# Channel sums in free columns of chunk banks, two VectorE operands in PSUM, and one weight panel's low halves on VectorE

## The diff under test

The low halves of panel 2 move from GpSimd to VectorE, between the first and the second of three copies (`keep_raw`). The channel sums (mean) and the square sums (variance) go into columns 256 to 511 of the bank whose chunk has just been formed, behind that chunk; the square sums come one chunk later than before. The product of input gate and convolved input is written to PSUM for six of eight channel chunks, and the product with the square root reads it there; the other two chunks follow after the first scan. The reciprocal of the standard deviation is written to PSUM and read from there. The first GA chunk waits for 13 instead of 15 gate sigmoids.

```diff
--- before.py
+++ after.py
@@ -139,7 +139,7 @@
 
 SPLIT = list(range(1, NMIX))
 
-POOL_LO = list(range(2, K_YB + 1)) + [K_WOUT + 2, K_WOUT + 3]
+POOL_LO = list(range(3, K_YB + 1)) + [K_WOUT + 2, K_WOUT + 3]
 DVE_LO = [k for k in SPLIT if k not in POOL_LO]
 HI_SLOT, MIX_SLOT = SEG, 2 * SEG
 
@@ -147,6 +147,8 @@
 GFIN_SLOT = 8
 HALVED = 2
 LRU_BANKS = 6
+IN_PSUM = 6
+MEAN_AFTER, SQUARES_AFTER = 2 * (K_GB + 2), 2 * (K_YA + 1)
 WLO_PARTS = 2
 
 
@@ -318,11 +320,11 @@
         pe_lru = sem("pe_lru")
         act_lru = sem("act_lru")
         dve_lru = sem("dve_lru")
+        dve_in = sem("dve_in")
         dve_cmul = sem("dve_cmul")
         dve_conv = sem("dve_conv")
         dve_tap = sem("dve_tap")
         dve_rtap = sem("dve_rtap")
-        pe_sum = sem("pe_sum")
         dve_cent = sem("dve_cent")
         dve_chunks = sem("dve_chunks")
         gp_chunks = sem("gp_chunks")
@@ -577,7 +579,7 @@
                 if k in (K_YB - 1, K_YB):
                     load_unit(2 * LOW + k - K_YB + 1)
                 if k == K_YB + 1:
-                    sp.wait_ge(pe_sum, 2)
+                    sp.wait_ge(pe_chunk, KC + SQUARES_AFTER + 1)
                     load_unit(2 * LOW + 2)
                 if k == K_WOUT - 1:
                     load_unit(2 * LOW + 3)
@@ -739,7 +741,7 @@
                 if k % 2 and k > 3:
                     act.wait_ge(dve_cmul, k // 2 * 2 - 2)
                 if k == 1:
-                    act.wait_ge(dve_raw, 4)
+                    act.wait_ge(dve_raw, 2)
                 for j in range(2):
                     c = k // 2 * 2 + j
                     act.wait_ge(pe_chunk, KC + 2 * k + j + 1)
@@ -872,20 +874,20 @@
             take_gb(0)
             weight_hi(K_YA)
             take_gb(1)
-            act.wait_ge(pe_sum, 1)
-            act.activation(lnw[:, 0, :], ps[:, 2, 0:T], ACT.Copy, scale=1.0 / D).then_inc(act_mean, 1)
+            act.wait_ge(pe_chunk, KC + MEAN_AFTER + 1)
+            act.activation(lnw[:, 0, :], ps[:, MEAN_AFTER % 4, T:2 * T], ACT.Copy, scale=1.0 / D).then_inc(act_mean, 1)
             weight_hi(K_YA + 1)
             take_gb(2)
             for h, half in enumerate(C_HALVES):
-                act.wait_ge(dve_lru, 4 + h)
+                act.wait_ge(dve_lru, 3 + h)
                 act.activation(bufA_r[:, half, 0:T], chunks(state)[:, half, :], ACT.Copy).then_inc(act_split, 1)
             for h, half in enumerate(C_HALVES):
                 act.wait_ge(dve_cent, h + 1)
                 act.activation(bufB[:, half, :], cpad[:, half, CONVW - 1:], ACT.Square).then_inc(act_sq, 1)
             weight_hi(K_YA + 2)
             take_gb(3)
-            act.wait_ge(pe_sum, 2)
-            act.activation(lnw[:, 2, :], ps[:, 5, 0:T], ACT.Sqrt, scale=1.0 / D, bias=stat[:, 20:21]).then_inc(act_sq, 1)
+            act.wait_ge(pe_chunk, KC + SQUARES_AFTER + 1)
+            act.activation(lnw[:, 2, :], ps[:, SQUARES_AFTER % 4, T:2 * T], ACT.Sqrt, scale=1.0 / D, bias=stat[:, 20:21]).then_inc(act_sq, 1)
             weight_hi(K_YA + 3)
             take_ya(0)
             weight_hi(K_YB)
@@ -1062,11 +1064,16 @@
                 v.tensor_tensor(uT_pair(u_lo, b), uT_pair(u_full, b), uT_pair(u_hi, b).bitcast(F32), ALU.subtract
                                 ).then_inc(dve_split, 1)
 
-            for half, hi_sem, lo_sem in ((0, act_whi_early, dve_wlo_early), (1, act_whi, dve_wlo)):
+            def lo_half(k, half):
                 cols = slice(half * PANEL // 2, (half + 1) * PANEL // 2)
-                v.wait_ge(hi_sem, 1)
-                v.tensor_tensor(ring_r[:, MIX_SLOT + 1, cols], ring[:, MIX_SLOT + 1, cols],
-                                ring_r[:, HI_SLOT + 1, cols].bitcast(F32), ALU.subtract).then_inc(lo_sem, 1)
+                v.tensor_tensor(ring_r[:, MIX_SLOT + k, cols], ring[:, MIX_SLOT + k, cols],
+                                ring_r[:, HI_SLOT + k, cols].bitcast(F32), ALU.subtract
+                                ).then_inc((dve_wlo_early, dve_wlo)[half], 1)
+
+            v.wait_ge(act_whi_early, 1)
+            lo_half(1, 0)
+            v.wait_ge(act_whi, 1)
+            lo_half(1, 1)
             v.wait_ge(pe_par, 1)
             v.tensor_copy(par[:, :, :].rearrange("p k r -> p (k r)"), par_ps).then_inc(par_ready, 1)
             v.wait_ge(par_ready, 1)
@@ -1081,8 +1088,12 @@
             for c in range(2):
                 v.wait_ge(pe_chunk, KC + c + 1)
                 v.tensor_tensor(cpad[:, c, CONVW - 1:], ps[:, c, 0:T], lnw[:, 0, :], ALU.mult).then_inc(dve_first, 1)
-            for b in range(3):
-                keep_raw(b)
+            keep_raw(0)
+            v.wait_ge(act_whi, 2)
+            lo_half(2, 0)
+            lo_half(2, 1)
+            keep_raw(1)
+            keep_raw(2)
             v.wait_ge(act_lexp, 1)
             link(v.tensor_scalar(lru_ps[:, 2, :], lru_ps[:, 1, :], 2.0, None, ALU.add))
             link(v.reciprocal(lsc[:, 2, :], lru_ps[:, 2, :]))
@@ -1138,7 +1149,10 @@
             def input_gate():
                 v.wait_ge(act_lru, 2 * KC)
                 v.wait_ge(dve_conv4, KC)
-                v.tensor_tensor(bufD[:, :, :], bufD[:, :, :], bufB[:, :, :], ALU.mult).then_inc(dve_lru, 1)
+                v.tensor_tensor(chunks(state)[:, 0:IN_PSUM, :], bufD[:, 0:IN_PSUM, :], bufB[:, 0:IN_PSUM, :], ALU.mult
+                                ).then_inc(dve_in, 1)
+                v.tensor_tensor(bufD[:, IN_PSUM:, :], bufD[:, IN_PSUM:, :], bufB[:, IN_PSUM:, :], ALU.mult
+                                ).then_inc(dve_lru, 1)
 
             def decay_gate():
                 v.wait_ge(act_lru, 4 * KC + 1)
@@ -1157,18 +1171,24 @@
                                18: lambda: rnn_conv(3)})
             conformer_conv(3, {9: input_gate, 22: decay_gate})
 
-            v.wait_ge(dve_conv, KC)
             v.wait_ge(act_lru, 4 * KC + 2)
-            v.tensor_tensor(chunks(state), bufD[:, :, :], bufA[:, :, 0:T], ALU.mult).then_inc(dve_lru, 1)
-            v.wait_ge(dve_lru, 3)
-
+            v.wait_ge(dve_in, 1)
+            inputs = chunks(state)
+            v.tensor_tensor(inputs[:, 0:IN_PSUM, :], inputs[:, 0:IN_PSUM, :], bufA[:, 0:IN_PSUM, 0:T], ALU.mult
+                            ).then_inc(dve_in, 1)
+            v.wait_ge(dve_lru, 2)
             v.wait_ge(act_evac, 5 * KC)
             for h, half in enumerate(C_HALVES):
+                if h == 1:
+                    v.wait_ge(dve_conv, KC)
+                    v.tensor_tensor(inputs[:, IN_PSUM:, :], bufD[:, IN_PSUM:, :], bufA[:, IN_PSUM:, 0:T], ALU.mult
+                                    ).then_inc(dve_in, 1)
                 cols = slice(h * D, (h + 1) * D)
+                v.wait_ge(dve_in, 2 + h)
                 v.tensor_tensor_scan(state[:, cols], bufC[:, half, :].rearrange("p a b -> p (a b)"), state[:, cols],
                                      0.0, ALU.mult, ALU.add).then_inc(dve_scan, 1)
                 v.wait_ge(dve_scan, h + 1)
-                v.tensor_tensor(chunks(state)[:, half, :], bufG[:, half, :], chunks(state)[:, half, :], ALU.mult
+                v.tensor_tensor(inputs[:, half, :], bufG[:, half, :], inputs[:, half, :], ALU.mult
                                 ).then_inc(dve_lru, 1)
 
             centred = cpad[:, :, CONVW - 1:]
@@ -1186,9 +1206,9 @@
             v.wait_ge(dve_squares, 2)
             v.tensor_tensor(bufB[:, 0:2, :], bufB[:, 0:2, :], bufB[:, 4:6, :], ALU.add).then_inc(dve_chunks, 1)
             v.wait_ge(act_sq, 3)
-            link(v.reciprocal(lnw[:, 0, :], lnw[:, 2, :]))
+            link(v.reciprocal(ps[:, 6, 0:T], lnw[:, 2, :]))
             for half in C_HALVES:
-                v.tensor_tensor(centred[:, half, :], centred[:, half, :], bcast(lnw[:, 0:1, :], 1, KC // 2), ALU.mult
+                v.tensor_tensor(centred[:, half, :], centred[:, half, :], bcast(ps[:, 6:7, 0:T], 1, KC // 2), ALU.mult
                                 ).then_inc(dve_norm, 1)
             for h, half in enumerate(C_HALVES):
                 operand_lo(4 + h, bufC_r[:, half, :], bufC[:, half, :], cpad_r[:, half, 0:T])
@@ -1530,14 +1550,14 @@
             def wait_low_half(k, c):
 
                 if k not in POOL_LO:
-                    if k == DVE_LO[0] and c == 0:
-                        pe.wait_ge(dve_wlo_early, 1)
-                    elif c == (KC // 2 if k == DVE_LO[0] else 0):
+                    if k in DVE_LO[:2] and c == 0:
+                        pe.wait_ge(dve_wlo_early, DVE_LO.index(k) + 1)
+                    elif c == (KC // 2 if k in DVE_LO[:2] else 0):
                         pe.wait_ge(dve_wlo, DVE_LO.index(k) + 1)
                 elif c % (KC // WLO_PARTS) == 0:
                     pe.wait_ge(gp_wlo, WLO_PARTS * POOL_LO.index(k) + c // (KC // WLO_PARTS) + 1)
 
-            def split_panel(k, x_hi, x_lo, before, operand=None):
+            def split_panel(k, x_hi, x_lo, before, operand=None, after=None):
 
                 w_hi, w_lo = slot_kn(ring_r, HI_SLOT + k % SEG), slot_kn(ring_r, MIX_SLOT + k % SEG)
 
```

(47 more changed lines are left out.)

## The computation

```python
def token_mixer(u, ...):
    z = u @ w_in                                   # 1024 x 6144
    u_rnn, u_gelu, c_val, c_gate, z_ga, z_gb = split(z)
    h = rg_lru(causal_depthwise_conv(u_rnn, rnn_conv_w, rnn_conv_b), ...)
    y_a = (h * gelu(u_gelu)) @ w_rnn_out
    c = c_val * sigmoid(c_gate)
    c = causal_depthwise_conv(c, conf_conv_w, conf_conv_b)      # 31 taps
    c = silu(layer_norm(c, conf_ln_g, conf_ln_b))
    y_b = c @ w_conf_out
    mixed = sigmoid(z_ga) * y_a + sigmoid(z_gb) * y_b
    return mixed @ w_out

def rg_lru(x, w_r, b_r, w_i, b_i, a_param):
    r, i = sigmoid(block_diag(x, w_r, b_r)), sigmoid(block_diag(x, w_i, b_i))
    a = exp(LRU_C * r * log_sigmoid(a_param))
    bx = sqrt(1 - a * a) * (i * x)
    return scan(h[t] = a[t] * h[t - 1] + bx[t])
```

## Where the time went without the edit

| what | value |
|---|---|
| median of three runs | 445.84 us |
| the profiled execution, its own time | 442.92 us |
| its span in the profile | 440.1 us |
| PE busy | 416.6 us (95%) |
| DVE busy | 236.5 us (54%) |
| ACT busy | 202.0 us (46%) |
| POOL busy | 156.4 us (36%) |
| chain that ended last: PE, DVE | 51%, 35% |
| of it DVE L1120, the 31-tap convolution | 21% |
| PE at L1580 waiting for ACT L762 (mean sums) | 0.4 us, once |
| POOL L701, low parts of the last three panels before YB's end | 158.81 us to 175.99 us, 6 instructions |

### Profiler output for the unedited kernel

How to read it: one execution, slowest core, us unless ns; L and a number is a source line. 1 busy time by engine, 2 the same in 40 slices (tenths; PEclk the granted TensorE clock), 3 DMA queues, 4 the chain that set the end, 5 groups by cost and what they waited for, 6 DMA issues and landing times.

```text
span 440.1 us, 9389 instructions
## 1 busy us (share of the span) xinstructions
PE 416.6 (95%) x3722; PEld 341.2 (78%) x3722; DVE 236.5 (54%) x527; ACT 202.0 (46%) x344; POOL 156.4 (36%) x97
## 2 busy tenths in 40 slices
PE   8999999999999999999999899969789999999992
PEld 8899999998999999999987556634555575565751
DVE  2989999999999977985365121111102111211115
ACT  7774556849987499466152313210302033032123
POOL 4299998885999959007100000000000000000001
PEclk9999999999999999999999999998969999999998
DMA  8996888863676398979996999999999999999972
GB/s 294 295 288 221 293 292 290 294 239 97 149 233 201 113 373 287 333 243 363 407 375 234 420 418 421 418 414 417 421 421 418 422 414 421 422 419 420 413 288 97
DMA packets 58770, 143.03 MB, mean 325 GB/s; under 512 B 5044, under 2 KB 43964, under 8 KB 47976
## 3 DMA queue, kind: packets, MB, share of 16 engines
q1 hardware_dynamic: 58712, 142.44, 85.4%
q10 hardware_dynamic: 16, 0.00, 0.0%
HBM read 141.39 MB, written 1.05 MB: 324 GB/s over the span
## 4 chain that ended last, share of the span: by engine, by line
PE 51%; DVE 35%; DMA 4%; ACT 4%; SPq 2%; issue 2%; POOLq 0%; POOL 0%; ACTq 0%; DVEq 0%
DVE ps L1120 21%; PE ps L1767 14%; PE ps L1728 8%; PE ps L1827 6%; PE ps L1519 5%; PE ps L1520 5%; PE ps L1521 5%; DMA ring<-in_w_up 4%; PE ps L1700 3%; PE ps L1470 3%; DVE ps L1133 1%; ACT xslot L949 1%; SPq L537 1%; DVE cpad L1179 1%; DVE ps L1168 1%
## 5 line engine op out<-in xcount | busy, mean ns | idle before, releaser
L701 POOL TENSOR_TENSOR ring_r<-ring,ring_r 128x1024 fp32r<-128x1024 f32 x58 | 147.6, 2575 | 48.1 <-ACT ring_r L754 47.9
L1519 PE MATMUL ps<-u_hi,ring_r 128*128 128x256 f32 x368 | 102.2, 278 | 0.9 <-ACT bufC L842 0.5
L1520 PE MATMUL ps<-u_lo,ring_r 128*128 128x256 f32 x368 | 101.6, 276 | 0.0
L1521 PE MATMUL ps<-u_hi,ring_r 128*128 128x256 f32 x368 | 101.6, 276 | 0.0
L1120 DVE SCALAR_TENSOR_TENSOR ps<-cpad,par,ps 128x256 f32<-128x256 f32 x232 | 92.1, 482 | 1.1 <-ACT ps L787 1.1
L707 POOL TENSOR_TENSOR hres<-xslot,ring 128x512 f32<-128x512 f32 x1 | 1.3, 1269 | 223.7 <-ACT xslot L1008 223.7
L754 ACT ACTIVATE ring_r<-ring 128x2048 fp32r<-128x2048 f32 x34 | 65.3, 1920 | 11.3 <-DMA ring<-in_w_in 6.1
L1519 PEld LDWEIGHTS ps<-u_hi,ring_r 128*128 128x128 f32 x368 | 69.1, 188 | 1.7 <-ACT bufC L842 0.9
L1520 PEld LDWEIGHTS ps<-u_lo,ring_r 128*128 128x128 f32 x368 | 69.1, 188 | 0.0
L1521 PEld LDWEIGHTS ps<-u_hi,ring_r 128*128 128x128 f32 x368 | 69.1, 188 | 0.0
L1384 DVE SCALAR_TENSOR_TENSOR y_lo<-ps,wslot,y_hi 128x1024 fp32r<-128x1024 f32 x9 | 11.6, 1283 | 72.4 <-ACT y_hi L945 72.4
(11 more groups left out here) (285 smaller groups left out, 704.5 us busy)
## 6 DMA issues: line engine op xcount, KB each, us to landing
ring<-in_w_in SPq DMA_DIRECT2D x22, 1024.0 KB, 5.4
ring<-in_w_gate SPq DMA_DIRECT2D x16, 1024.0 KB, 12.3
ring_high<-in_w_gate SPq DMA_DIRECT2D x16, 1024.0 KB, 23.2
ring<-in_w_up SPq DMA_DIRECT2D x16, 1024.0 KB, 16.3
ring<-in_w_down SPq DMA_DIRECT2D x12, 1024.0 KB, 18.8
ring<-in_w_down SPq DMA_DIRECT2D x20, 512.0 KB, 13.1
extra<-in_w_up SPq DMA_DIRECT2D x8, 1024.0 KB, 25.7
ring<-in_w_rnn_out SPq DMA_DIRECT2D x4, 1024.0 KB, 5.0
```

What stands on the lines that cost most here:

```text
L701: gp.tensor_tensor(ring_r[:, MIX_SLOT + k % SEG, cols], ring[:, MIX_SLOT + k % SEG, cols], ring_r[:, HI_SLOT + k % SEG, cols].bitcast(F32) ...
L1519: pe.matmul(dst, w_hi(k), x_hi(k), start=(k == 0), stop=False)
L1520: pe.matmul(dst, w_hi(k), x_lo(k), start=False, stop=False)
L1521: last = pe.matmul(dst, w_lo(k), x_hi(k), start=False, stop=(k == KC - 1))
```

## A guess before measuring

Both TensorE, nearly saturated, and VectorE's unbroken chain were taken to bound the mixer. YB's operand, 0.5 us later start less 1.9 us shorter subtraction, starts the mixture 1.4 us earlier: 444.4 us, range 442.2 to 446.8.

## On the chip

The kernel now needs 0.77% more time.

The changed kernel took 448.48 us (median of 7 runs, 447.52 to 450.68) against 445.84 us (7 runs, 443.62 to 449.30) before: a ratio of 1.0077 with a 95% interval of 1.0041 to 1.0112. It is slower, by 2.6 us between the medians and 3.4 us by the ratio. The profiled executions differ more, 444.7 us against 440.1 us of span, and all of that lies in the mixer: VectorE's last residual add starts at 226.76 us instead of 221.98 us, and what follows takes 217.9 us against 218.1 us.

A forecast was written before the change was run, and what follows sets the result against it.

The forecast's parts named there:

- one chunk later is slack enough: TensorE in the mixer: placing the square sums one chunk later removes its stall there, about 0.6 us.
- the product that reads PSUM: VectorE's 4.43 us product, reading PSUM for six of eight chunks, should cost about 2.8 us, 1.6 us less.
- The first tap: Start of VectorE's convolution: starts about 2.1 us later, behind two low halves costing 2.35 us; the convolution ends as much later.
- The normalisation: VectorE after the variance: falls from 5.12 us to about 2.5 us, most of it hidden by ScalarE's fixed order.
- The last subtraction: VectorE, for YB's second operand half: falls from 3.09 to about 1.2 us as GpSimd finishes panel 28 some 2 us sooner.
- TensorE's small stalls: Mixer: stalls at the recurrence, mean sums, square sums and panel 2 are lost, some 1.8 us in all.
- the 0.3 us at panel 2: TensorE's small stall at panel 2, forecast to go: 0.3 us of some 1.8 us.
- the 0.4 us at the mean sums: TensorE's small stall at the mean (channel) sums, forecast to go: 0.4 us of some 1.8 us.
- The shorter wait of the recurrence: TensorE's wait for the recurrence's sigmoids: about 0.5 us of stall forecast to go.
- the net gain of 1.4 us at YB's operand: YB's second operand half, ended near 177.1 us before: subtraction starts 0.5 us later, runs 1.9 us shorter, 1.4 us net.
- The way to the other side: GpSimd still busy at the last subtraction, 0.5 us delay stays on YB's operand, first scale and square root slip: 446.8 us.
- VectorE's 0.5 us of delay: Centring, and with it ScalarE's squares, square root and SiLU, comes about 0.5 us later: later first tap less the product's gain.

## Review

### Why the prediction was wrong

444.4 us was forecast, in a range of 442.2 to 446.8 us, with a chance of 0.12 for a loss of over 0.5%; 448.48 us was measured, 0.77% above the kernel before (0.41 to 1.12%).

**The main cause, and the step that failed: "one chunk later is slack enough".** The prediction took the move of the square sums behind the next chunk as a gain of 0.6 us, the length of TensorE's wait for VectorE there. With the new form and place of the sums put alone into the kernel before, the time rose from 444.69 to 447.92 us, by 0.67% (0.31 to 1.02%); with the same form but the square sums at their old place it was 446.44 us, 0.13% above (0.26% below to 0.52% above). In the changed kernel, moving them forward by one chunk and nothing else brought it from 0.77% to 0.26% above the kernel before (0.11% below to 0.62% above). The two kernels with the sums alone, 12 runs each, differ by 2.2 us in their means (0.7 to 3.7 us). So, by these runs, the later place of the square sums makes most of the loss. One run does not fit: the changed kernel with only panel 2's low halves back on GpSimd keeps the late sums and took 0.33% more than the kernel before (0.01 to 0.65%), where three others with late sums took 0.66 to 0.70% more.

**How the later place costs, as far as it is shown.** Before the change, two waits of TensorE ran side by side: for the square sums' inputs, and for the bank of the next chunk. The sums stood ahead of the second wait, so their 0.8 us of matmuls ran in its shadow, and 0.6 us was all that showed of the first. With the sums alone changed, TensorE sat out 1.9 us for the bank, the last 0.7 us of them after the sums' inputs were ready at 158.78 us, and then formed the chunk in 2.8 us. The sums ran at 162.3 us, 3.5 us after their inputs were ready, now with nothing to hide in, and ScalarE's square root, on the way to YB's operands, waited 2.39 us for them. TensorE paid 0.8 us for the sums themselves and 0.5 us of waiting at YB. The prediction had read the slack from the engine that waited, without asking what stood behind it in that engine's order and who needed the result. This accounts for 1.3 us in one execution. In the changed kernel itself the square root was later still, but TensorE was 3.8 us late at YB (179.55 against 175.75 us) and did not wait there; by which path the late sums cost it the rest was not shown, nor whether they make the slow pace described in the last section more frequent.

**The cost that was not priced: splitting the input gate.** The prediction priced the product that reads PSUM and said nothing of the instruction that must put it there. In two pieces the gate took 6.6 us instead of 2.3 us, more than the 1.2 us that the product gave back (4.43 to 3.2 us; forecast 1.6 us). Each piece reads two operands from SBUF and has to let GpSimd's half panel under way finish, up to 2.4 us. With the gate alone split in the kernel before, without PSUM, the pieces took 1.82 and 2.88 us. The page "SBUF — State Buffer" of the Trainium skill (SBUF: two separate sides) says that a VectorE operation with two SBUF inputs and a GpSimd operation that reads SBUF hold a shared port in turn, each for its whole instruction; the traces agree, with those 2.88 us for a quarter of the elements.

**That cost does not explain the time.** It and the 2.35 us of low halves put VectorE's convolution end from 137.5 to 143.4 us, stalled TensorE for 3.1 us and halved its clock for 2.8 us; by the two traces alone it looks like nearly the whole story. With both taken back the kernel still took 447.74 us, 0.66% above the kernel before (0.30 to 1.02%); and with only the square sums moved forward, a 2.8 us stall at the same place still in the trace, it was at 0.26%. Why so large a stall costs so little on the median was not shown. It can be argued: TensorE's pace varies from execution to execution (below), and in one with the slow pace from the start TensorE comes 3 us later to the gate evacuation and has nothing to wait for.

**What held, and by luck.** The first tap came about 2.1 us later for the moved halves (2.47 us less 0.36 us of an earlier start difference). The normalisation took 2.35 us (forecast 2.5). The last subtraction took 1.23 us (forecast 1.2), but not for the reason given: GpSimd was to finish its panel 2 us sooner and finished 1.4 us later, at 177.40 instead of 175.99 us; the subtraction escaped it only because it started 4.9 us late itself, at 178.83 us. Of TensorE's small stalls, summed to 1.8 us, the 0.3 us at panel 2 stayed (0.2 us), and the 0.4 us at the mean sums gave way to the 3.1 us one. The shorter wait of the recurrence, put alone into the kernel before, gave 0.7 us at its place and nothing clear at the end (0.67% below to 0.11% above). But the net gain of 1.4 us at YB's operand was never there: its second half ended at 180.06 us, 3.0 us later than before instead of 1.4 us earlier, behind a square root that was 4.95 us late (165.54 against 160.59 us).

**The way to the other side.** The prediction named a late square root as part of it, at 446.8 us, but as the result of VectorE's 0.5 us of delay, not of the sums' own place.

### What to carry to other kernels

When a small product moves to a later slot of a saturated engine, count its slack at the consumer of its result, and look at what else the engine waits for between the two slots: here 0.8 us of work placed ahead of a wait was free, and the same work behind that wait was paid in full and made its consumer wait as well. An instruction with two SBUF operands beside a busy GpSimd should be priced per instruction as well as per element (here up to one half panel, 2.4 us, of waiting each), so splitting it can be dear and its cost depends on where it lands. And a stall found by comparing two traces is a candidate, not a cause: here the largest one in sight could be taken away without moving the time clearly, and most of the loss came with a step that this pair of traces made look small.

### What the runs showed of the hardware that was not expected

TensorE's unbroken streams of 128x256 matmuls ran at one of two paces, 113.4 or 117.8 ns from start to start, at a granted clock of 1.00 in both. In these ten traces a stream kept its pace until its next break, and then either could follow. The same 659 instructions ran at the first pace in the kernel before and at the second in others in which nothing ahead of them differed. TensorE by stretches (stretch, its length, PE busy and matmuls, granted clock, DMA share, GB/s), of the kernel before:

```profile
60.00:90.00 30.00, 30.00 (x267) 1.00 0.82 287
110.00:130.00 20.00, 20.00 (x179) 1.00 0.63 172
182.00:200.00 18.00, 18.00 (x162) 1.00 0.76 264
```

and of the changed kernel with the gate in one piece and the low halves on GpSimd again ("both delays back" in the table):

```profile
60.00:90.00 30.00, 30.00 (x257) 1.00 0.78 269
110.00:130.00 20.00, 20.00 (x172) 1.00 0.56 161
182.00:200.00 18.00, 18.00 (x155) 1.00 0.88 313
```

267 against 257 matmuls in 30 us, 162 against 155 in 18 us. Mean intervals in the profiled execution of each kernel, in ns, between breaks:

| kernel | to about 100 us | first GA chunk to the mean sums | behind the square sums |
|---|---|---|---|
| before | 113.4 | 113.4 | 113.4 |
| changed | 113.4 | 113.4 | 117.8 |
| changed, gate in one piece | 113.4 | 117.8 | 117.8 |
| changed, low halves on GpSimd | 113.4 | 113.4, then 117.8 | 117.8 |
| changed, square sums earlier | 113.3 | 113.4 | 117.8 |
| changed, both delays back | 117.8 | 117.8 | 117.8 |
| before, gate in two pieces | 117.8 | 113.4 | 113.4 |
| before, sums of the change | 113.4 | 113.4 | 117.7, then 113.4 |
| before, sums of the change, square sums at their old place | 117.8 | 117.8 | 117.8 |
| before, shorter wait | 113.4 | 113.4 | 117.8 |

The 4.4 ns are 2.9 us over 659 matmuls and, as an estimate, 5.8 us over the mixer's three longest streams of about 1,330. That is about the size of the spread between the runs of one kernel (442.95 to 449.30 us for the kernel before in one set of 24), though that the pace makes the spread was not shown. It is one reason why a pair of traces misleads: of the 4.8 us by which the changed kernel's mixer ended later in its profiled execution, 1.6 us is the slow pace of 359 matmuls behind the changed kernel's square sums. What chooses the pace stays open. Behind the square sums it was the slow one in all eight kernels with the change's sums or without the recurrence's longer wait, and the fast one in the other two; but with the sums at their old place, and with the shorter wait alone, the slow pace came without a clear loss, and each row is a single execution.
